# A mixture-of-experts stage with permuted token slots, late slot tables and a reordered last pair

**Trace summary.** The page is one execution under the profiler, slowest core; times in us unless marked ns, Lnnn a source line. Parts: engine busy times, 40 slices in busy tenths (PEclk is TensorE's granted clock), DMA queues, the critical chain, the costliest instruction groups (busy, mean ns, idle before and its releaser), DMA issues.

```text
span 1123.2 us, 21981 instructions
## 1 busy us (share of the span) xinstructions
PE 1005.1 (89%) x9295; PEld 676.4 (60%) x9295; DVE 532.7 (47%) x1044; ACT 316.0 (28%) x691; POOL 255.7 (23%) x196
## 2 busy tenths in 40 slices
PE   2999999999898888887998999998898988889895
PEld 1899999998455577776996543433333333334342
DVE  3596775315884356766713443333333223233344
ACT  2443334425453244435323411111001101111112
POOL 0564555552002233433353000000000000000000
PEclk9899999998898999999998889999999999999998
DMA  9844244235070500103323799999999999999993
GB/s 335 272 153 148 76 150 142 83 139 199 1 293 15 190 4 4 41 4 116 139 104 126 299 371 366 428 427 427 427 428 428 427 428 428 427 426 421 424 418 137
DMA packets 55890, 277.22 MB, mean 247 GB/s; under 512 B 6536, under 2 KB 16136, under 8 KB 40576
## 3 DMA queue, kind: packets, MB, share of 16 engines
q1 hardware_dynamic: 52272, 268.16, 59.7%
q0 software_dynamic: 3536, 7.85, 1.9%
HBM read 276.16 MB, written 4.72 MB: 250 GB/s over the span
## 4 chain that ended last, share of the span: by engine, by line
PE 62%; DMA 24%; DVE 10%; issue 2%; ACT 2%; SPq 1%; DVEq 0%
DMA ring_b<-in_w_up 19%; PE ps L906 17%; PE ps L1381 12%; PE ps L1211 6%; PE ps L1401 4%; DMA kv<-in_w_down 4%; PE ps L854 2%; PE ps L784 2%; PE ps L1013 1%; PE ps L979 1%; DVE temp L2109 1%; PE ps L1130 1%; PE ps L1183 1%; DVE ring_b L2134 1%; DMA ring_a<-in_w_ada 1%
## 5 line engine op out<-in xcount | busy, mean ns | idle before, releaser
L906 PE MATMUL ps<-h_hi,w_split 128*128 128x386 f32 x720 | 186.5, 340 | 0.0
L1381 PE MATMUL ps<-ring_b,temp 128*64 128x512 f32 x512 | 123.0, 636 | 29.3 <-DMA ring_b<-in_w_up 29.3
L684 POOL TENSOR_TENSOR w_split<-ring_a,w_split 128x1024 fp32r<-128x1024 f32 x46 | 114.4, 2490 | 91.8 <-ACT w_split L1518 91.8
L906 PEld LDWEIGHTS ps<-h_hi,w_split 128*128 128x128 f32 x720 | 131.0, 188 | 2.8 <-issue 2.1
L906 PE MATMUL ps<-h_lo,w_split 128*128 128x386 f32 x360 | 122.1, 339 | 0.0
L1381 PE MATMUL ps<-ring_a,temp 128*64 128x512 f32 x512 | 115.9, 606 | 5.3 <-DMA ring_a<-in_w_gate 4.4
L2356 DVE SCALAR_TENSOR_TENSOR temp<-temp,silu_c,ps 128x512 f32<-128x512 f32 x16 | 12.0, 748 | 225.9 <-PE ps L1381 225.9
L1401 PE MATMUL ps<-mix,temp 128*64 128x512 f32 x256 | 114.8, 602 | 4.8 <-DMA kv<-in_w_down 3.4
L1401 PE MATMUL ps<-kv,temp 128*64 128x512 f32 x256 | 114.9, 603 | 0.0
L1381 PEld LDWEIGHTS ps<-ring_b,temp 128*64 128x64 f32 x512 | 42.5, 146 | 108.1 <-issue 103.4
L1934 DVE SCALAR_TENSOR_TENSOR temp<-ps,pc,temp 128x386 f32<-128x386 f32 x136 | 84.3, 620 | 4.8
(11 more groups left out here) (366 smaller groups left out, 1826.7 us busy)
## 6 DMA issues: line engine op xcount, KB each, us to landing
ring_b<-in_w_up SPq DMA_DIRECT2D x24, 2048.0 KB, 17.9
ring_a<-in_w_gate SPq DMA_DIRECT2D x22, 2048.0 KB, 17.4
mix<-in_w_down SPq DMA_DIRECT2D x15, 2048.0 KB, 14.4
kv<-in_w_down SPq DMA_DIRECT2D x15, 2048.0 KB, 19.1
ring_a<-in_w_in SPq DMA_DIRECT2D x11, 2048.0 KB, 7.7
ring_a<-in_w_gate SPq DMA_DIRECT2D x12, 1024.0 KB, 17.8
ring_b<-in_w_up SPq DMA_DIRECT2D x12, 1024.0 KB, 19.0
ring_a<-in_w_ada SPq DMA_DIRECT2D x4, 2048.0 KB, 8.8
```

What stands on the lines that cost most here:

```text
L684: nc.gpsimd.tensor_tensor(w_split[:, n % 4, 1, :, :], slots[slot_of[load]][:, :, c:c + P], w_split[:, n % 4, 0, :, :].bitcast(fp32), ALU.s ...
L906: last = nc.tensor.matmul(ps[:, block_bank(n), OUT0:OUT0 + ROW], w[:, k, :], h[:, k, :], start=(k == 0 and x == 0), stop=(k == KD - 1 and ...
L1381: last = nc.tensor.matmul(ps[64 * e:64 * e + 64, 2 + n, :], xg_t[:, k, 64 * e:64 * e + 64], slots[2 * n + e][:, k, :], start=(k == 0), sto ...
```

**Starting point.**

| | before |
|---|---|
| time, median of 3 runs | 1124.88 us (1124.87 to 1125.03) |
| the profiled execution's own time | 1124.97 us |
| its span in the trace | 1123.2 us |
| PE busy | 1005.1 us (89%) |
| VectorE (DVE) busy | 532.7 us (47%) |
| ScalarE (ACT) busy | 316.0 us (28%) |
| GpSimd (POOL) busy | 255.7 us (23%) |
| DMA, whole span | 277.22 MB, 247 GB/s on average |
| chain that ended last, by engine | PE 62%, DMA 24%, DVE 10% |

**Task.**

```python
def hier_moe(h, lp):
    ...
    comb = jnp.einsum('tk,tke->te', gate,
                      jax.nn.one_hot(ids, N_EXPERTS, dtype=jnp.float32)).astype(h.dtype)   # top 2 of 32 experts
    ...
        a = jnp.einsum('td,edf->tef', t, lp['w_gate'][sl])
        u = jnp.einsum('td,edf->tef', t, lp['w_up'][sl])
        act = jax.nn.silu(a) * u * comb[:, sl, None]
        out = out + jnp.einsum('tef,efd->td', act, lp['w_down'][sl])
...
    x = x + gt2 * hier_moe(h, lp)
...
    y_prompt = rmsnorm(xc, final_norm_w)
    y_sample = rmsnorm(xl, final_norm_w)
```

**Patch.**

- A new mask `row_rank` stands in for `iota` when the selections are made: slot c of an expert now holds the token of rank 32·(c // 32) + 8·(c mod 4) + (c mod 32) // 4, instead of rank c.
- The first slot table has pairs 0 and 1, the second pairs 2 to 4; the gather of pair 1 starts with the first table.
- The selections of pairs 5 to 15 are made on VectorE after pair 0, and their slot products on PE in the turn of pair 3, behind its down products. `e_y_hi` has another place in memory, so that the selections can live that long.
- In the last pair both hidden products stand before the spread of pair 14; three parts of that spread come before the turn of the activations and three behind. The last spread goes tile by tile over six banks without waiting for the additions, and the normalisation of a tile waits for its own two halves only. The last down load comes in four parts instead of three.

```diff
-HALF_MASKS = [...]
+HALF_MASKS = [...] + ["row_rank"]
...
-        INFO = ((0, 1, 0, 0), (1, 5, 1, 0), (5, NPAIR, 4, 0))
+        INFO = ((0, 2, 0, 0), (2, 5, 1, 0), (5, NPAIR, 4, 0))
+        LATE_SLOTS = 3
...
+        SPREAD_BEFORE, SPREAD_LAST = (7, 0, 1), (7, 0, 1, 2, 3, 4)
...
-                    for part in range(3):
-                        sp.wait_ge(down_mm, (3 * i - 2, 3 * i, 3 * i)[part])
+                    for part in range(4):
+                        if part < 2:
+                            sp.wait_ge(down_mm, (3 * i - 2, 3 * i)[part])
...
-            pool.wait_ge(slots_ready, 2)
+            pool.wait_ge(slots_ready, 1)
             pool.wait_ge(h2_stored, 16 * TT)
             next_gather(1)
+            pool.wait_ge(slots_ready, 2)
+            for i in range(2, INFO[2][0]):
+                pool.wait_ge(xg_in, (i - 1) * 16)
+                next_gather(i)
             pool.wait_ge(slots_ready, 3)
-            with pool.Fori(2, NPAIR) as i:
+            with pool.Fori(INFO[2][0], NPAIR) as i:
...
             def slot_products(g):
-                pe.wait_ge(sel_ready, g + 1)
+                pe.wait_ge(sel_ready, (2, 2, 3)[g])
...
+            def spread_part(i, at, n, t, bank):
+                pe.wait_ge(y_lo, 2 * i + n + 1)
+                pe.wait_ge(acc_added, at)
+                nc.tensor.matmul(ps[:, bank, :], sel_r[:, t * P:(t + 1) * P], e_y_hi[:, n * 512:(n + 1) * 512], start=True, stop=False)
+                nc.tensor.matmul(ps[:, bank, :], sel_r[:, t * P:(t + 1) * P], e_y_lo[:, n * 512:(n + 1) * 512],
+                                 start=False, stop=True).then_inc(spread_mm, 1)
...
             down_products(0)
-            slot_products(2)
             pe.wait_ge(slots_ready, 2)
             turn_rows(1)
-            pe.wait_ge(slots_ready, 3)
...
-            for i in range(1, EARLY):
+            for i in range(1, LATE_SLOTS + 1):
                 pair_products(i)
-            with pe.Fori(EARLY, NPAIR - HALVED) as i:
+            slot_products(2)
+            with pe.Fori(LATE_SLOTS + 1, NPAIR - HALVED) as i:
                 pair_products(i)
...
             hidden_products(NPAIR - 1, 0)
-            spread(NPAIR - 2)
             hidden_products(NPAIR - 1, 1)
-            turn_hidden(NPAIR - 1)
-            pe.wait_ge(acc_added, 6 * (NPAIR - 1) + TT)
+            for m in range(2 * TT):
+                if m == TT:
+                    turn_hidden(NPAIR - 1)
+                spread_part(NPAIR - 2, 6 * (NPAIR - 2) + m + 1, m // TT, m % TT, SPREAD_BEFORE[m % 3])
             down_products(NPAIR - 1)
-            spread(NPAIR - 1)
+            for m in range(2 * TT):
+                spread_part(NPAIR - 1, 6 * (NPAIR - 1) + TT, m % 2, m // 2, SPREAD_LAST[m])
...
-                act.wait_ge(acc_added, 6 * NPAIR + t + 1)
+                act.wait_ge(acc_added, TT + 6 * (NPAIR - 1) + 2 * t + 2)
...
-            iota = mask("iota")[:, 0:CAP].unsqueeze(1).unsqueeze(1)
+            iota = mask("row_rank")[:, 0:CAP].unsqueeze(1).unsqueeze(1)
...
-            dve.wait_ge(h2_stored, 16 * TT)
-            selections(sel_b, 5, 13, 5)
             activations(0)
             slot_group(1)
-            selections(sel_c, 13, 15, 13)
-            selections(sel_d, 15, 16, 15).then_inc(sel_ready, 1)
...
-            slot_group(2)
             turned_half(1)
             remains(0)
             dve.wait_ge(x1t_ready, TT)
-            with dve.Fori(1, NPAIR - 1) as i:
+            dve.wait_ge(h2_stored, 16 * TT)
+            selections(sel_b, 5, 13, 5)
+            selections(sel_c, 13, 15, 13)
+            selections(sel_d, 15, 16, 15).then_inc(sel_ready, 1)
...
+            for i in range(1, LATE_SLOTS + 1):
+                pair_steps(i)
+            slot_group(2)
+            with dve.Fori(LATE_SLOTS + 1, NPAIR - 1) as i:
+                pair_steps(i)
+            slot_scales(NPAIR - 1)
             activations(NPAIR - 1)
-            slot_rows(NPAIR - 1)
+            for m in range(2 * TT):
+                add_part(NPAIR - 2, m, m // TT, m % TT, SPREAD_BEFORE[m % 3])
+            slot_columns(NPAIR - 1)
             evict(NPAIR - 1)
             remains(NPAIR - 1)
-            add_spread(NPAIR - 1)
+            for m in range(2 * TT):
+                add_part(NPAIR - 1, m, m % 2, m // 2, SPREAD_LAST[m])
...
+    out["row_rank"] = 32 * (c // 32) + 8 * (c % 4) + (c % 32) // 4 + 0 * p
```

More of the change, by code:

```diff
@@ L56 @@
 MASKS = ["ident", "ones", "upper", "lower", "upper64", "lower64", "ones64", "strict_up", "iota"]
-HALF_MASKS = ["eye", "unit", "incl0", "incl1", "bias0", "bias1"] + [f"lev{d}_{m}" for d in (0, 1) for m in LEVELS]
+HALF_MASKS = ["eye", "unit", "incl0", "incl1", "bias0", "bias1"] + [f"lev{d}_{m}" for d in (0, 1) for m in LEVELS] + ["row_rank"]
 MI = {n: i * P for i, n in enumerate(MASKS)}
@@ L98, in hybrid_step @@
         with nc.sbuf_tensor("below_sel_a", [P, 4096], fp32), nc.sbuf_tensor("sel_a", [P, 5, TT, 2 * CAP], fp32r) as sel_a:
+            pass
+        with nc.sbuf_tensor("below_e_y_hi", [P, 4096], fp32), nc.sbuf_tensor("e_y_hi", [P, D_MODEL], fp32r) as e_y_hi:
             pass
@@ L137, in hybrid_step @@
             pass
-        with nc.sbuf_tensor("e_y_hi", [P, D_MODEL], fp32r) as e_y_hi, nc.sbuf_tensor("below_e_y_lo", [P, 6656 - D_MODEL], fp32), \
+        with nc.sbuf_tensor("below_e_y_lo", [P, 6656], fp32), \
                 nc.sbuf_tensor("e_y_lo", [P, D_MODEL], fp32r) as e_y_lo, nc.sbuf_tensor("sel_r", [P, TOK], fp32r) as sel_r:
@@ L604, in expert_load @@
                 else:
-                    lo, hi = ((0, 2), (2, 3), (3, 4))[part]
-                    sp.dma_start(down[s][:, lo:hi, :], src[:, lo:hi, :]).then_inc(last_down_in[part], 16)
+                    lo, hi = ((0, 2), (2, 3), (3, 4), (3, 4))[part]
+                    at = (slice(0, D_MODEL), slice(0, D_MODEL), slice(0, 512), slice(512, D_MODEL))[part]
+                    sp.dma_start(down[s][:, lo:hi, at], src[:, lo:hi, at]).then_inc(last_down_in[part] if part < 3 else down_in, 16)
             sp.wait_ge(unit_mm, 4)
@@ L1399, in down_products @@
                         pe.wait_ge(last_down_in[max(f - 1, 0)], 32)
+                    elif last_pair and f == FK - 1:
+                        pe.wait_ge(down_in, 32 * NPAIR)
                     for e in range(2):
@@ L1834, in _ @@
             turned_half(1)
-            act.wait_ge(info_mm, 4)
+            act.wait_ge(info_mm, 3)
             rounded(0)
@@ L2356, in activations, with add_part, slot_columns, slot_scales @@
                 V.scalar_tensor_tensor(e_act, e_silu, at_pair(slot_gate, i), ps[:, 3, :], ALU.mult, ALU.mult).then_inc(hact_ready, 1)
+            def add_part(i, m, n, t, bank):
+                dve.wait_ge(spread_mm, i * 6 + m + 1)
+                a = y_acc[:, t, n * 512:(n + 1) * 512]
+                V.tensor_tensor(a, a, ps[:, bank, :], ALU.add).then_inc(acc_added, 1)
             def add_spread(i):
                 for m in range(2 * TT):
[L2360 to L2363, removed]
+                    add_part(i, m, m // TT, m % TT, (7, 5, 6)[m % 3])
+            def slot_columns(i):
+                V.tensor_scalar(sel_r[:, :], iota_w, slot_info[:, i, 0:1] if isinstance(i, int) else slot_info[:, bass.ds(i, 1), 0], None, ALU.is_equal)
             def slot_rows(i):
-                V.tensor_scalar(sel_r[:, :], iota_w, slot_info[:, i, 0:1] if isinstance(i, int) else slot_info[:, bass.ds(i, 1), 0], None, ALU.is_equal)
+                slot_columns(i)
+                slot_scales(i)
+            def slot_scales(i):
                 V.tensor_scalar(gt2_slot, gt2_row[:, 0, :], at_pair(slot_class[:, 0, :], i), None, ALU.mult).then_inc(gt2_ready, 1)
@@ L2406, in _, with pair_steps @@
             dve.wait_ge(x1t_ready, TT)
-            with dve.Fori(1, NPAIR - 1) as i:
+            dve.wait_ge(h2_stored, 16 * TT)
+            selections(sel_b, 5, 13, 5)
+            selections(sel_c, 13, 15, 13)
+            selections(sel_d, 15, 16, 15).then_inc(sel_ready, 1)
+            def pair_steps(i):
                 activations(i)
@@ L2413, in _ @@
                 remains(i)
-            add_spread(NPAIR - 2)
+            for i in range(1, LATE_SLOTS + 1):
[4 more added lines that the diff above has]
+            slot_scales(NPAIR - 1)
             activations(NPAIR - 1)
-            slot_rows(NPAIR - 1)
+            for m in range(2 * TT):
+                add_part(NPAIR - 2, m, m // TT, m % TT, SPREAD_BEFORE[m % 3])
+            slot_columns(NPAIR - 1)
             evict(NPAIR - 1)
             remains(NPAIR - 1)
-            add_spread(NPAIR - 1)
+            for m in range(2 * TT):
+                add_part(NPAIR - 1, m, m % 2, m // 2, SPREAD_LAST[m])
             def finish(t):
```

**Estimate beforehand.** From about 713 us on, expert-weight loads were taken to bound the kernel. Gains of 2 us (earlier PE), 1.5 us (permuted slots) and 3.4 us (last pair and tail) sum to 6.9 us, giving 1118.0 us, range 1114.5 to 1121.5.

**Effect.** Run time went down by 0.63%.

The changed kernel takes 1117.24 us (median of 4 runs, 1116.08 to 1118.38) against 1124.88 us (4 runs, 1122.52 to 1125.03). The ratio is 0.9937, with a 95% interval of 0.9919 to 0.9955. The prediction was 1118.0 us.

A forecast was written before the change was run, and what follows sets the result against it.

The forecast's parts named there:

- The late tables: Ahead of the loads' stage: slot products, 3.78 us, move into pair 3's slack; only load gaps fill, 2 us, bounds 1 and 3.78.
- the feared delay of later loads: Turn of pair 3: moved slot products delay pair 5's loads, 3.78 us come back whole; part of 1127.5 us case, slower 0.04.
- The permuted slots: Gathers over 14 pairs: even ranks take up to one 4 KB row per pair off the busiest engine; 1.5 us, bounds 0 and 2.
- the reordered last pair: Last pair: 3.37 us of spread leave the hidden products' gap, about 1.2 us stay ahead of the down products; 2.2 us won.
- The last spread: Tail: first output tile complete after two adds of about 0.62 us instead of four (2.49 us); 1.2 us won.

**Why the prediction came out right, and where it missed.**

The measured 7.6 us (1124.88 to 1117.24) lie near the 6.9 us of the sum, and this is partly luck: one term of the sum was wrong, two others were too small by 0.7 us each, and the times of one kernel differ by some microseconds from run to run. In a second series the changed kernel was 5.4 us faster (1116.65 against 1122.08 us). In the traces, from the first down load of pair 1, before which nothing that the change is for has happened, to the end, 6.0 us are saved (458.5 us before, 452.55 us as the mean of two traces of the changed kernel). With single parts of the change undone on the chip, in this stretch:

| part of the change | predicted, us | measured by undoing it, us |
|---|---|---|
| slot tables of pairs 5 to 15 made late | 2 | 2.7 |
| permuted slots | 1.5 | 2.2 |
| spread of pair 14 behind both hidden products | 2.2 | 0.0 |
| last spread tile by tile | 1.2 | 0.9 |
| sum | 6.9 | 5.8 |

The sum leaves 0.2 us for what was not undone alone: the earlier gather of pair 1 and the last down load in four parts.

- **Main cause.** The experts' stage is bound by the loads of the weights, at 427 GB/s with a DMA share of 1.01. The change wins because this stream of loads has fewer gaps at its start and fewer gathered rows on one DMA engine that sets its pace: with the slot tables of pairs 5 to 15 back behind pair 0 the stretch grew by 2.7 us, with rank r back in slot r by 2.2 us. Together they are 4.9 of the 6.0 us. The medians of these runs say the same: 3.4 and 3.3 us faster than the kernel before, where the whole change was 5.4 us faster.
- **The late tables.** The step said that the 3.78 us of slot products leave PE's chain, but that the loads can give back only their gaps. That held for the loads: the DMA share between 690 and 700 us went from 0.92 to 1.02, and with the tables early it fell to 0.94 and 365 GB/s again. The turn of pair 3 had room for the products, so the feared delay of later loads did not come. But the step left out a second cost of the early tables. Behind the slot products the granted clock of PE was 0.50 (1.2 GHz) for some 6 us in both kernels that have the tables behind pair 0, and the hidden products of pair 1 took 16.91 us in the kernel before and 15.29 us with the tables put back, against 13.98 us in the changed kernel, where the clock is 1.00 here. So PE came out of these products 6.75 us earlier, not 3.8, and of this 2.7 us arrived at the end. The term of 2 us was low: it priced the gap of one stretch and left the clock out. How the 2.7 us divide between the products and the clock stays open.
- **The permuted slots.** The step said that dealing the ranks out takes up to one 4 KB row per pair off the busiest DMA engine. That the rows' place sets the period is shown by making it worse: with a permutation that puts 8 rows of one expert on one engine in nearly every pair, the kernel took 1124.71 us, 0.22% more than the kernel before (1121.90 us beside it), and from pair 3 on every pair lasted 30.6 to 30.7 us. In the kernel before a pair lasted 30.04, 30.36 or 30.64 us with 4, 6 or 8 rows on one engine, the first of the second expert. The Trainium skill ("DMA: Bandwidth & Descriptors", The descriptor swizzle) states that groups of four partitions, 32 apart, are written by one engine. The rows counted that way on this engine give the nine periods before, so the trace agrees. "Busiest" holds for the sum over the pairs, not for each pair: 8 rows on another engine left pair 9 at 30.04 us. The term was too small, and the 2.2 us lie above its upper bound of 2: it took the average expert of 24 tokens, but second experts with 44 and 41 tokens put 8 rows on the engine. Over pairs 4 to 15 it has 60 rows with plain slots and 45 with permuted ones, and 15 rows at 0.153 us are 2.3 us (estimate).
- **The step that failed: the reordered last pair.** The prediction took the 3.37 us of spread between the two hidden products as time that PE could save, less 1.2 us for the parts that stay ahead of the down products. In the kernel before PE began the up products behind the spread without a wait, but the wait was hidden behind the spread. In the changed kernel the load of the last up half is 23.84 us in flight, and PE stands idle for 0.87 and 1.31 us before the two halves of the up products. These 2.18 us and the 1.2 us leave nothing of the 3.37 us. With the spread back in its old place the last down products began 432.6 us after the first down load of pair 1, against 432.4 us: the order is worth nothing.
- **The last spread.** That the first token tile is complete after two additions was right: the old order costs 0.9 us more, for 1.2 us predicted. The term was a little too large because the second half's rounding must be done before the first tile is; in the changed kernel PE begins its second spread product only at 1105.81 us, 0.77 us behind the first, and this comes off the 1.79 us by which the additions on the chain shrink (2.49 to 0.70 us).

**What to carry to other kernels.**

Where a stage is bound by loads, work taken off an engine ahead of it counts only as far as it closes gaps in the stream of loads: look at the DMA share window by window. Small transfers that are uneven over the DMA engines can cost what the engine with the most rows over the stage writes, not the average: here the period of the loads followed that engine's rows. Deal the rows out evenly. An instruction that starts without a wait does not show that its data came early: look at when the load lands, before moving away the work that stands ahead of it. And work on PE's chain can cost more than its own time: look at the granted clock behind it.

**What the runs showed of the hardware.**

A gathered row of 4 KB shows in the period of a 12 MB pair when it falls on the DMA engine with the most rows over the stage: 0.15 us per row, so 30.04, 30.36 and 30.64 us for 4, 6 and 8 rows in the kernel before. The averages hardly show it: 277.29 MB move with the permuted, the plain and the crowded slots, and the mean DMA share from 790 to 1000 us is 1.01, 1.01 and 1.00. Which rows an engine writes had to be counted from the routing, as no row shows a single engine.

The granted clock of PE fell from 1.00 to 0.50 (2.4 to 1.2 GHz) in or just behind the 33 slot products of 128x6 in all eight traces: behind pair 0 in the two kernels that have them there, and in the turn of pair 3 in the other six. There it cost the changed kernel nothing: from the up products of pair 3 to the end it takes 387.18 us, and the kernel with the tables behind pair 0 takes 387.11 us.
